# Sliding attention with V held still and turned back, and later weights for experts 5 to 8: one inference step of a hybrid encoder on one Trainium2 core

## The chip, the cores and the metric

The kernel runs on one core of one Trainium2 chip. The metric is the device time of one execution in microseconds (us), as a median over runs. Engines are called as the profile calls them: PE is the matmul engine (PEld its weight loads), DVE the vector engine, ACT the scalar engine, POOL GpSimd, SP the queue that issues most DMAs.

## The reference

One layer over 1024 prompt rows and 64 sample rows of width 1024. What matters here is the sliding attention and the expert layer:

```python
def sink_attention(q, k, v, bias, sinks):
    sc = einsum('...qhgd,...shd->...hgqs', q, k) * SCALE + bias
    m = maximum(max(sc, -1), sink)
    e = exp(sc - m)
    pr = e / (sum(e) + exp(sink - m))
    return einsum('...hgqs,...shd->...qhgd', pr, v)   # 8 query heads, 2 kv heads, 64 wide
...
e_idx, w_top = two best of the 8 experts in the best of 4 groups, row by row
hid = silu(h @ w_gate[e]) * (h @ w_up[e]) * weight
y = x + sum over the row's two experts of hid @ w_down[e]
```

## The kernel before

The rows are cut into nine tiles of 128 (the ninth holds the sample rows). The program runs through fixed stages: input projection, forgetting attention ("fox"), sliding attention, output projection with router, 32 experts, final norm. Each engine has its own instruction list, written out by hand; engines meet at semaphores, and a list never overtakes itself.

**Sliding attention** goes through 36 steps n: four pairs of query heads g, nine tiles i in each. A step handles two heads (one for each kv head). On PE, step n is: `strans(n)` (L1724) turns the probabilities of step n, `sqk(n + 2)` (L1689) makes the scores two steps ahead, `spv(n - 1)` (L1734) multiplies turned probabilities by V. In `spv` the probabilities, 128x128, are the operand that is held still, and V, 128x64, streams past; the result has rows on partitions and lands in bank 6, in one of two halves by parity. In the steps with i = 4, 6 and 8 of the first three pairs PE also turns queries of the next pair into bank 7 (`s_turn`, L1673: four tiles, four tiles, one tile); ACT and DVE then take the high half (`s_high`, L791) and the low half (`s_low`, L1162) out of that bank.

DVE's list in step n: `scopy(n)` (copy of turned probabilities), `smax(n + 2)` (row maximum of the scores), `snorm(n - 1)` (reciprocal L1197, then the product with the result L1201). ACT's: `sexp(n + 1)` (two exponentials), `scopy(n)`. In the steps n = 8, 11, ..., 29 ACT rounds a slice of the output weights (L841) and DVE takes its remainder (L1219), each at the end of the step.

```python
dve: scopy(n); smax(n + 2); snorm(n - 1)     # then s_low, then w_out_l, where due
pe.wait_ge(s["s_od"], n + 1)                 # spv(n), L1739: snorm(n - 1) done
```

**Experts.** The weights of an expert (three DMAs of 512 KB) go to one of eight slots. SP issues experts 0 and 1 (counted from 0) after the last `spv`, experts 2 to 6 when the output projection is done (L506 to L508), and expert 7 when the router's table is there. POOL gathers the rows of each expert from DRAM with an indirect DMA (`gather`, L581): it copies one column of the row numbers `ids` into `idx` (L583), then issues the DMA (L586). PE turns the gathered rows (L1858) when their semaphore `g_in` has come, then runs gate and up (L1865) and down (L1871).

Of the kernel before, what the change touches and what calls it, by code (L numbers as in the profile page):

```python
# [12 lines left out]
ACT = mybir.ActivationFunctionType  # L13
AX = mybir.AxisListType

P = 128
# [4 lines left out]
NT = NP_T + 1  # L21
SAMPLE = NP_T
NK = NT + PAST // P
DH = 64
NH = 8
# [8 lines left out]
TOK = NT * P  # L34
# [5 lines left out]
NSLOT = 8  # L40
# [5 lines left out]
def build(nc, t):  # L46

    ctx = ExitStack()
    with ctx:
# [51 lines left out]
        sprobT = [cut(big, at + u * 4 * P, 4 * P) for u in range(2)]  # L101
# [14 lines left out]
        ids = cut(big, at, 2 * NTILES).bitcast(I32)  # L116
# [34 lines left out]
        swa_t = swa[:, :].rearrange("p (t n) -> p t n", t=NT)  # L151
# [32 lines left out]
        oTs = cut(work, at, P)  # L184
        at += P
        assert at <= 6 * D
        skv, skv_at = sb_at("skv", [P, 2 * 2 * DH])
# [53 lines left out]
        ident, upto, ones = cf[:, 0:P], cf[:, P:2 * P], cf[:, 2 * P:3 * P]  # L241
# [83 lines left out]
        NW = 4 * NT  # L325
# [37 lines left out]
        def skeytile(i, b):  # L363

            return i - 1 + b if i < SAMPLE else [NT, SAMPLE][b]
# [4 lines left out]
        def _(sp):  # L370
# [133 lines left out]
                send_h(i, i % 2)  # L504

            sp.wait_ge(s["om_done"], NT)  # L506
            for k in range(2, NSLOT - 1):
                expert(k)  # L508
            sp.wait_ge(s["r_table"], 1)
            expert(NSLOT - 1)  # L510
# [54 lines left out]
        def _(pool):  # L565
# [15 lines left out]
            def gather(tt, k):  # L581

                pool.tensor_copy(idx[:, k:k + 1], ids[:, ds(tt * 2, 1)]).then_inc(s["idx_set"], 1)  # L583
                pool.wait_ge(s["idx_set"], tt + 1)
                pool.sem_inc(s["pool_went"], 1)
                pool.indirect_dma_start(  # L586
                    out=hg[k], out_offset=None, in_=h_dram,
                    in_offset=bass.IndirectOffsetOnAxis(ap=idx[:, k:k + 1], axis=0),
                    bounds_check=TOK - 1, oob_is_err=False).then_inc(g_in[k], 16)
# [20 lines left out]
                scatter(tt, k)  # L610

            for tt in range(4):
                gather(tt, tt)
            pool.wait_ge(s["gT_done"], 2)
            gather(4, 0)
            for tt in range(4):
# [39 lines left out]
        def _(act):  # L656
# [153 lines left out]
            def sexp(n):  # L810
                lo = P if n % NT == 0 else 0
                act.wait_ge(s["s_nm"], n + 1)
                if n >= 2:
                    act.wait_ge(s["s_pT"], 2 * (n - 1))
                if n >= 4:
                    act.wait_ge(s["s_od"], n - 2)
                for u in range(2):
                    act.activation(sprob[n % 2][:, u, lo:2 * P + 1], ps[n % 2][:, 512 * u + lo:512 * u + 2 * P + 1], ACT.Exp,  # L818
                                   bias=nm[:, 2 * (n % 2) + u:1 + 2 * (n % 2) + u],
                                   accum_out=rs[:, 2 * (n % 4) + u:1 + 2 * (n % 4) + u]).then_inc(s["s_exp"], 1)  # L820

            def scopy(n):
                lo = P if n % NT == 0 else 0
                act.wait_ge(s["s_pT"], 2 * n + 2)
                if n >= 2:
                    act.wait_ge(s["s_pv"], n - 1)
                act.activation(sprobT[n % 2][:, 2 * P + lo:4 * P], bank[5][:, lo:2 * P], ACT.Copy).then_inc(s["s_cps"], 1)

            sexp(0)
            for n in range(NW):  # L830
                g, i = n // NT, n % NT
                if n + 1 < NW:
                    sexp(n + 1)
                scopy(n)
                if i in S_AT and g < 3:
                    a, b = SSG[S_AT[i]]
                    s_high(6 + 3 * g + S_AT[i], a, b, 7, False, g * NT + b)
                if n in WO_AT:
                    act.wait_ge(s["w_out_in"], 16)
                    c = WO_AT.index(n)  # L840
                    act.activation(w_out_h[:, c, :], fox[:, c * D + w_out_at:(c + 1) * D + w_out_at], ACT.Copy).then_inc(s["wo_hi_set"], 1)  # L841


            def norm_o(i, u):
# [128 lines left out]
        def _(dve):  # L973
# [220 lines left out]
            def snorm(n):  # L1194
                g, i = n // NT, n % NT
                dve.wait_ge(s["s_exp"], 2 * n + 2)
                dve.reciprocal(rc[:, 2 * (n % 2):2 * (n % 2) + 2], rs[:, 2 * (n % 4):2 * (n % 4) + 2]).then_inc(s["s_rc"], 1)  # L1197
                dve.wait_ge(s["s_rc"], n + 1)
                dve.wait_ge(s["s_pv"], n + 1)
                o = o_all[:, i, :].rearrange("p (b g d) -> p b g d", g=4, d=DH)[:, 2:4, g, :]  # L1200
                dve.tensor_tensor(o, bank[6][:, (n % 2) * P:(n % 2) * P + P].rearrange("p (v d) -> p v d", v=2),  # L1201
                                  rc[:, 2 * (n % 2):2 * (n % 2) + 2, None].to_broadcast([P, 2, DH]), ALU.mult).then_inc(s["s_od"], 1)

            smax(0)
# [1 line left out]
            for n in range(NW):  # L1206
                g, i = n // NT, n % NT
                scopy(n)
                if n + 2 < NW:
                    smax(n + 2)  # L1210
                if n >= 1:
                    snorm(n - 1)
                if i in S_AT and g < 3:
                    a, b = SSG[S_AT[i]]
                    s_low(6 + 3 * g + S_AT[i], a, b, 7, False)
                if n in WO_AT:
                    c = WO_AT.index(n)
                    dve.wait_ge(s["wo_hi_set"], c + 1)
                    dve.tensor_tensor(w_out_l[:, c, :], fox[:, c * D + w_out_at:(c + 1) * D + w_out_at], w_out_h[:, c, :].bitcast(F32),  # L1219
                                      ALU.subtract).then_inc(s["wo_lo_set"], 1)  # L1220
            snorm(NW - 1)


# [273 lines left out]
        def _(pe):  # L1497
# [236 lines left out]
            def spv(n):  # L1734
                i = n % NT
                first = 1 if i == 0 else 0
                pe.wait_ge(s["s_cpv"], n + 1)
                pe.wait_ge(s["s_cps"], n + 1)
                pe.wait_ge(s["s_od"], n + 1)  # L1739
                for v in range(2):  # L1740
                    for b in range(first, 2):
                        m = skeytile(i, b)
                        val = swa_t[:, m, NH * DH + (2 + v) * DH:NH * DH + (3 + v) * DH] if m < NT else skv[:, (2 + v) * DH:(3 + v) * DH]
                        mm = pe.matmul(bank[6][:, (n % 2) * P + v * DH:(n % 2) * P + (v + 1) * DH],  # L1744
                                       sprobT[n % 2][:, (2 * v + b) * P:(2 * v + b + 1) * P], val, start=(b == first), stop=(b == 1))
                mm.then_inc(s["s_pv"], 1)

            sqk(0)
            sqk(1)
            for n in range(NW):  # L1750
                g, i = n // NT, n % NT
                strans(n)
                if n + 2 < NW:
                    sqk(n + 2)
                if n >= 1:
                    spv(n - 1)
                if i in S_AT and g < 3:
                    a, b = SSG[S_AT[i]]
                    pe.wait_ge(s["s_hi"], 6 + 3 * g + S_AT[i])
                    pe.wait_ge(s["s_lo"], 6 + 3 * g + S_AT[i])  # L1760
                    s_turn(7, False, g + 1, a, b)
            spv(NW - 1)


            def transpose_o(i, u):
# [224 lines left out]
```

## Time and profile before

| | |
|---|---|
| median of 3 runs | 957.94 us (957.83 to 959.48) |
| the profiled execution's own time | 959.17 us |
| its span, first to last instruction | 957.3 us |
| PE busy, in the span | 829.1 us (87%) |
| DVE, ACT, POOL busy | 459.7, 331.6, 82.9 us |
| sliding attention, about | 436 to 530 us of the span |
| start of the expert layer, about | 670 to 705 us of the span |
| experts | 705 to 905 us of the span |

All times inside the profile are counted from the span's start. A timeline row gives start, duration, engine, line, operation, output and inputs; a bracket says how long the engine sat idle before and what released it. The starts of PE rows follow each other closely when PE is the limit; the idle time of other engines then costs nothing.

### The profile page before, as it was taken

What the parts mean: (1) busy time and instruction counts of PE and PEld (TensorE: products, weight loads), DVE (VectorE), ACT (ScalarE), POOL (GpSimd) and SP (SyncE); (2) the same over time, 40 slices, a digit from 0 to 9 for tenths busy, and PEclk for the clock granted to TensorE, in tenths of its full rate; (3) what the DMA queues carried; (4) which work ended last, traced back from release to release, by engine and by line L of the source; (5) the groups of instructions that cost most, each with busy time, mean ns of one, the idle gap of its engine ahead of it and who ended that gap; (6) DMA issues with size and microseconds to landing.
All of it is one profiled execution on the core that took longest, in us unless ns stands there. A gap on an engine that the chain in (4) does not pass through costs nothing.

```text
span 957.3 us, 16435 instructions
## 1 busy us (share of the span) xinstructions
PE 829.1 (87%) x6131; PEld 716.0 (75%) x6131; DVE 459.7 (48%) x1142; ACT 331.6 (35%) x837; POOL 82.9 (9%) x138
## 2 busy tenths in 40 slices
PE   4999999999979889899999799999299999999500
PEld 3999999999957666677888588887276777777300
DVE  4731110111156656555776454663437555444377
ACT  5531111101146566655666343232022222222123
POOL 0000000000000000000000000000323334443100
PEclk9999999999979999999999799999589999999855
DMA  8211114110450411005000421120988999972195
GB/s 265 92 31 45 45 44 135 45 44 31 68 166 23 53 37 26 2 1 221 2 2 2 178 89 65 68 78 23 377 291 333 343 323 331 339 285 80 54 387 183
DMA packets 62498, 124.61 MB, mean 130 GB/s; under 512 B 13387, under 2 KB 34723, under 8 KB 62435
## 3 DMA queue, kind: packets, MB, share of 16 engines
q1 hardware_dynamic: 53219, 105.91, 32.9%
q0 software_dynamic: 9216, 17.85, 5.2%
q8 instruction: 41, 0.67, 0.3%
q14 instruction: 22, 0.18, 0.1%
HBM read 108.72 MB, written 30.73 MB: 146 GB/s over the span
## 4 chain that ended last, share of the span: by engine, by line
PE 75%; DVE 11%; ACT 5%; DMA 4%; issue 4%; SPq 0%; POOLq 0%; DVEq 0%; POOL 0%; ACTq 0%
PE ps L1517 34%; PE ps L1865 11%; PE ps L1871 5%; PE ps L1744 4%; PE ps L1858 3%; PE ps L1626 2%; DVE big L1124 2%; PE ps L1610 2%; PE ps L1720 2%; PE ps L1731 2%; PE ps L1641 2%; PE ps L1804 2%; ACT big L757 1%; DMA out_y_prompt<-big 1%; PE ps L1682 1%
## 5 line engine op out<-in xcount | busy, mean ns | idle before, releaser
L1517 PE MATMUL ps<-wg_hi,xl 128*128 128x256 f32 x576 | 163.4, 284 | 0.3 <-DVE wg_lo L996 0.3
L1517 PE MATMUL ps<-wg_hi,xh 128*128 128x256 f32 x576 | 163.0, 283 | 0.0
L1517 PE MATMUL ps<-wg_lo,xh 128*128 128x256 f32 x576 | 163.0, 283 | 0.0
L1517 PEld LDWEIGHTS ps<-wg_hi,xl 128*128 128x128 f32 x576 | 110.5, 192 | 0.5 <-issue 0.5
L1517 PEld LDWEIGHTS ps<-wg_lo,xh 128*128 128x128 f32 x576 | 110.6, 192 | 0.0
L1517 PEld LDWEIGHTS ps<-wg_hi,xh 128*128 128x128 f32 x576 | 110.5, 192 | 0.0
L1865 PEld LDWEIGHTS ps<-fox,work 128*128 128x128 f32 x320 | 60.6, 190 | 19.4 <-issue 12.2
L1865 PE MATMUL ps<-fox,work 128*128 128x256 f32 x320 | 72.5, 379 | 2.0 <-DVE work L1415 2.0
L1415 DVE COPY work<-ps 128x512 f32<-128x512 f32 x32 | 22.1, 692 | 94.8 <-PE ps L1858 94.7
L1000 DVE COPY fox<-ps 128x256 f32 (+1 forms) x27 | 11.4, 422 | 101.8 <-PE ps L1517 101.8
L1517 PE MATMUL ps<-w_out_h,oTl 128*128 128x512 f32 x144 | 58.9, 409 | 1.5 <-DVE oTl L1258 1.5
L757 ACT ACTIVATE big<-big,nm 128x384 f32<-128x384 f32 (+7 forms) x72 | 54.1, 752 | 12.2 <-DVE nm L1124 12.0
L1626 PE MATMUL ps<-cf,big 128*128 128x128 f32 x312 | 48.8, 283 | 10.5 <-ACT big L757 7.0
L1517 PE MATMUL ps<-w_out_h,oTh 128*128 128x512 f32 x144 | 57.3, 398 | 0.0
L1517 PE MATMUL ps<-w_out_l,oTh 128*128 128x512 f32 x144 | 57.1, 396 | 0.0
L1626 PEld LDWEIGHTS ps<-cf,big 128*128 128x128 f32 x312 | 35.4, 143 | 18.1 <-ACT big L757 11.9
L682 ACT ACTIVATE fox<-ps 128x256 f32 (+1 forms) x27 | 10.4, 387 | 109.2 <-PE ps L1517 109.2
L568 POOL IOTA swa<- 128x128 f32 x1 | 0.2, 233 | 529.4 <-DVE big L1201 529.4
L903 ACT ACTIVATE big<-ps 128x128 f32<-128x128 f32 x32 | 8.9, 278 | 96.9 <-PE ps L1865 96.9
L1000 DVE COPY swa<-ps 128x256 f32<-128x256 f32 x14 | 5.9, 425 | 68.5 <-PE ps L1517 68.5
L818 ACT ACTIVATE big<-ps,nm 128x257 f32<-128x257 f32 (+1 forms) x72 | 32.8, 464 | 16.0 <-DVE nm L1184 15.9
L1871 PE MATMUL ps<-fox,big 128*128 128x512 f32 x80 | 37.7, 594 | 0.4 <-ACT big L909 0.4
(295 smaller groups left out, 1770.1 us busy)
## 6 DMA issues: line engine op xcount, KB each, us to landing
fox<-in_w_gate SPq DMA_DIRECT2D x20, 512.0 KB, 4.6
fox<-in_w_up SPq DMA_DIRECT2D x20, 512.0 KB, 6.3
fox<-in_w_down SPq DMA_DIRECT2D x20, 512.0 KB, 6.5
work<-in_w_in SPq DMA_DIRECT2D x8, 1024.0 KB, 5.5
fox<-y_rows SPq DMA_DIRECT2D x16, 512.0 KB, 7.1
h_rows<-big SPq DMA_DIRECT2D x9, 512.0 KB, 2.7
work<-in_x_prompt SPq DMA_DIRECT2D x8, 512.0 KB, 4.6
fox<-in_w_out SPq DMA_DIRECT2D x1, 4096.0 KB, 14.0
```

The source lines that it names most:

```text
L757: act.activation(prob[u][:, 0:w], prob[u][:, 0:w], ACT.Exp, bias=nm[:, 2 * (n % 2) + u:2 * (n % 2) + u + 1], scale=-1.0, accum_out=rs[:, 2 ...
L818: act.activation(sprob[n % 2][:, u, lo:2 * P + 1], ps[n % 2][:, 512 * u + lo:512 * u + 2 * P + 1], ACT.Exp, bias=nm[:, 2 * (n % 2) + u:1 + ...
L1124: dve.tensor_tensor_reduce(prob[u][:, 0:w], ps[u][:, 0:w], cB[it % 2][u][:, at_:at_ + w], -1.0, 3.0e38, ALU.add, ALU.min, nm[:, 2 * (n % 2 ...
L1415: dve.tensor_copy(hgT[u][:, 4:8, :], bank[1].rearrange("p (c k) -> p c k", c=4)).then_inc(s["gT_cv"], 1)
L1517: mm = pe.matmul(out, xs[a](c), ws[b](c), start=(c + k == 0), stop=(c == C - 1 and k == 2))
L1610: mm = pe.matmul(ps[u][:, at_:at_ + (m1 - m0) * P], q, key, start=(k == 0 and at_ // 512 != own // 512), stop=(k == 2), skip_group_check=True)
L1626: mm = pe.transpose(bank[b][:, (m % 4) * P:(m % 4) * P + P], prob[u][:, m * P:(m + 1) * P], ident)
L1641: mm = pe.matmul(bank[6][u * DH:u * DH + DH, 0:P], v, probT[u][n % 2][:, b * P:(b + 1) * P], start=(b == 0), stop=(b == nblk[i] - 1), skip ...
L1744: mm = pe.matmul(bank[6][:, (n % 2) * P + v * DH:(n % 2) * P + (v + 1) * DH], sprobT[n % 2][:, (2 * v + b) * P:(2 * v + b + 1) * P], val, ...
L1858: mm = pe.transpose(bank[c // 4][:, (c % 4) * P:(c % 4) * P + P], src[:, c, :], ident)
L1865: mm = pe.matmul(bank[2 + u][:, 0:2 * FE].rearrange("p (m f) -> p m f", m=2), hgT[u][:, c, :], wv[:, c, :, :], start=(c == 0), stop=(c == ...
L1871: mm = pe.matmul(bank[4 + n], ex["hidT"][u], w[:, 2 * D + 512 * n:2 * D + 512 * n + 512], start=True, stop=True)
```

## The change

In sliding attention the operands of `spv` change places: V is held still, 64 columns wide, for the two kv heads in the two column halves of the array, and the turned probabilities stream past, 128 wide. The result comes out with its rows along the free axis, as 64 + 64 head columns on partitions, always at the front of bank 6. ACT copies it to `oTs` (`s_copy_o`), and PE turns it back into bank 7 (`sback`), where `snorm` now reads it. `snorm` runs one step later (n - 2 instead of n - 1 in step n). `sback(n - 2)` stands in PE's step n between `strans(n)` and `sqk(n + 2)`; it waits for `oTs`, for `snorm` of the step before it (`s_od`), and for the high and low halves of every query turn issued so far, since these use bank 7 too. `s_turn` in step n waits for `snorm(n - 2)`.

In the expert layer SP issues experts 2 and 3 as before, then waits for the first two gathers before it issues experts 4 to 7 (the fifth to the eighth). The first four gathers take their row numbers from `ids` without a copy.

```diff
@@ sync @@
-            for k in range(2, NSLOT - 1):
+            for k in range(2, 4):
+                expert(k)
+            for k in range(2):
+                sp.wait_ge(g_in[k], 16)
+            for k in range(4, NSLOT - 1):
                 expert(k)
@@ gpsimd @@
             for tt in range(4):
-                gather(tt, tt)
+                pool.sem_inc(s["idx_set"], 1)
+                pool.sem_inc(s["pool_went"], 1)
+                pool.indirect_dma_start(
+                    out=hg[tt], out_offset=None, in_=h_dram,
+                    in_offset=bass.IndirectOffsetOnAxis(ap=ids[:, 2 * tt:2 * tt + 1], axis=0),
+                    bounds_check=TOK - 1, oob_is_err=False).then_inc(g_in[tt], 16)
@@ scalar @@
+            def s_copy_o(n):
+                act.wait_ge(s["s_pv"], n + 1)
+                act.wait_ge(s["oN_done"], NF + n)
+                act.activation(oTs, bank[6][:, 0:P], ACT.Copy).then_inc(s["oT_cp"], 1)
...
                 scopy(n)
+                if n >= 1:
+                    s_copy_o(n - 1)
@@ vector @@
-                dve.wait_ge(s["s_pv"], n + 1)
+                dve.wait_ge(s["oN_done"], NF + n + 1)
...
-                if n >= 1:
-                    snorm(n - 1)
+                if n >= 2:
+                    snorm(n - 2)
@@ tensor @@
+                if n:
+                    pe.wait_ge(s["oT_cp"], NF + n)
+                for b in range(first, 2):
+                    m = skeytile(i, b)
+                    for v in range(2):
+                        val = ...
+                        mm = pe.matmul(bank[6][v * DH:v * DH + DH, 0:P], val, sprobT[n % 2][:, (2 * v + b) * P:(2 * v + b + 1) * P],
+                                       start=(b == first), stop=(b == 1), skip_group_check=True)
+                mm.then_inc(s["s_pv"], 1)
+            def sback(n):
+                sides = 6 + sum(m % NT in S_AT and m // NT < 3 for m in range(min(n + 2, NW)))
+                pe.wait_ge(s["oT_cp"], NF + n + 1)
                 pe.wait_ge(s["s_od"], n + 1)
+                pe.wait_ge(s["s_hi"], sides)
+                pe.wait_ge(s["s_lo"], sides)
+                pe.transpose(bank[7][:, 0:P], oTs, ident).then_inc(s["oN_done"], 1)
...
                 strans(n)
+                if n >= 2:
+                    sback(n - 2)
                 if n + 2 < NW:
                     sqk(n + 2)
                 if n >= 1:
                     spv(n - 1)
                 if i in S_AT and g < 3:
+                    pe.wait_ge(s["s_od"], n)
```

PE's list in a step with a query turn, before (L1731 turns probabilities, L1704 to L1720 make scores, L1744 is the product with V, L1682 the query turn):

```order
L1731 MATMUL ps<-cf,big 128x128 x4
L1704 MATMUL ps<-cb 128x256 x2
L1706 MATMUL ps<-sinkp,cb 128x1 x2
L1720 MATMUL ps<-skl,sqh 128x256 x2
L1720 MATMUL ps<-swa_h,sql 128x256 x2
L1720 MATMUL ps<-swa_h,sqh 128x256 x2
L1744 MATMUL ps<-swa,big 128x64 x4
L1682 MATMUL ps<-cf,swa 64x128 x8
```

The same step of the changed kernel (L1750, L1723 to L1739, L1764 and L1701 are the four groups above, L1775 is `sback`):

```order
L1750 MATMUL ps<-cf,big 128x128 x4
L1775 MATMUL ps<-cf,work 128x128
L1723 MATMUL ps<-cb 128x256 x2
L1725 MATMUL ps<-sinkp,cb 128x1 x2
L1739 MATMUL ps<-skl,sqh 128x256 x2
L1739 MATMUL ps<-swa_h,sql 128x256 x2
L1739 MATMUL ps<-swa_h,sqh 128x256 x2
L1764 MATMUL ps<-big,swa 64x128 x4
L1701 MATMUL ps<-cf,swa 64x128 x8
```

The turn back stands ahead of the scores of step n + 2, so whatever it waits for, these scores wait for as well.

POOL's list at the first gathers, before (L583 is the copy of the row numbers, L586 the indirect DMA):

```order
L583 COPY big<-big 128x1
L586 DMA work<-h_rows,big 128x1024
L583 COPY big<-big 128x1
L586 DMA work<-h_rows,big 128x1024
L583 COPY big<-big 128x1
L586 DMA fox<-h_rows,big 128x1024
```

And in the changed kernel (L619 are the new gathers, L587 and L590 the old pair for the fifth):

```order
L619 DMA work<-h_rows,big 128x1024 x2
L619 DMA fox<-h_rows,big 128x1024
L619 DMA g<-h_rows,big 128x1024
L587 COPY big<-big 128x1
L590 DMA work<-h_rows,big 128x1024
```

Four copies are gone from between the first gathers; the order of SP's DMAs is the same, and only a wait is added between two of them.

## Rows read from the trace of the kernel before

**Rows 1.** Busy time by stretch: end of fox attention, then sliding attention.

```profile
core 0: us, PE busy (x) PEld busy (x) DVE busy (x) ACT busy (x) POOL busy (x), PEclk, DMA share, GB/s
427.00:437.00 10.00, 8.12 (x103) 6.15 (x102) 4.53 (x14) 3.92 (x10) 0.00 (x0) 1.00 0.56 192
441.00:530.00 89.00, 85.62 (x860) 76.67 (x858) 59.37 (x158) 55.87 (x192) 0.12 (x1) 1.00 0.06 21
```

**Rows 2.** Timeline of a plain step of sliding attention, PE and DVE.

```profile
444.52 0.38 PE L1704 MATMUL ps<-cb 128*128 128x256 bf16 x2
...
446.35 0.61 PE L1731 MATMUL ps<-cf,big 128*128 128x128 f32 x4
...
446.80 0.38 PE L1704 MATMUL ps<-cb 128*128 128x256 bf16 x2
...
447.68 1.10 PE L1744 MATMUL ps<-swa,big 128*128 128x64 f32 x8
447.79 0.69 DVE L1184 TENSOR_REDUCE nm<-ps 128x2 f32<-128x514 f32 x1 [0.55 <-PE ps L1720]
448.40 0.16 DVE L1197 RECIPROCAL rc<-rs 128x2 f32<-128x2 f32 x1
```

**Rows 3.** Costliest groups by line: V held still and turned back, in fox attention.

```profile
L1641 PE MATMUL ps<-big,fox 128*64 128x128 f32 x296 | 20.3, 280 | 0.0
L1651 PE MATMUL ps<-cf,work 128*128 128x128 f32 x36 | 11.6, 321 | 7.5 <-DVE kl L1093 5.7 <-DVE ql L1085 0.9 <-ACT work L771 0.8
```

**Rows 4.** Timeline of fox attention's last step: copy, reciprocal, product, PE's next work.

```profile
430.47 0.28 ACT L771 ACTIVATE work<-ps 128x128 f32<-128x128 f32 x1 [1.23 <-PE ps L1641]
...
431.16 0.17 DVE L1137 RECIPROCAL rc<-rs 128x2 f32<-128x2 f32 x1 [1.02 <-PE ps L1651]
431.36 0.29 DVE L1139 TENSOR_TENSOR big<-ps,rc 128x128 f32<-128x128 f32 x1
...
431.71 0.66 PE L1678 MATMUL ps<-cf,swa 128*128 128x128 f32 x4 [0.58 <-DVE big L1139]
```

**Rows 5.** Timeline of a step with a query turn of four tiles.

```profile
448.72 1.09 PE L1682 MATMUL ps<-cf,swa 128*64 128x128 f32 x16
...
450.23 0.38 PE L1704 MATMUL ps<-cb 128*128 128x256 bf16 x2
...
450.49 0.69 DVE L1167 SCALAR_TENSOR_TENSOR sql<-ps,sqh 128x512 fp32r<-128x512 f32 x1 [1.30 <-ACT sqh L798]
```

**Rows 6.** Timeline of a step with a slice of the output weights.

```profile
514.26 1.06 ACT L841 ACTIVATE w_out_h<-fox 128x1024 fp32r<-128x1024 f32 x1
...
515.49 1.21 DVE L1219 TENSOR_TENSOR w_out_l<-fox,w_out_h 128x1024 fp32r<-128x1024 f32 x1
...
516.62 0.41 DVE L1192 COPY big<-ps 128x256 f32<-128x256 f32 x1
```

**Rows 7.** Timeline of the last tile of a head pair and the two steps after it.

```profile
458.31 0.38 PE L1704 MATMUL ps<-cb 128*128 128x256 bf16 x2
...
460.25 0.44 PE L1682 MATMUL ps<-cf,swa 128*64 128x128 f32 x4
...
461.04 0.29 DVE L1167 SCALAR_TENSOR_TENSOR sql<-ps,sqh 128x128 fp32r<-128x128 f32 x1 [0.33 <-ACT sqh L798]
...
465.90 0.38 PE L1704 MATMUL ps<-cb 128*128 128x256 bf16 x2
```

**Rows 8.** Timeline of the first gather: row numbers ready, DMA issued, PE begins.

```profile
685.55 0.22 DVE L1330 SCALAR_TENSOR_TENSOR big<-ps,work 128x64 int32<-128x64 f32 x1
...
687.13 1.20 POOL L586 DMA_INDIRECT work<-h_rows,big  x1 [1.03 <-issue]
...
694.74 0.48 PE L1858 MATMUL ps<-cf,work 128*128 128x128 f32 x1 [9.47 <-DMA work<-h_rows,big]
```

**Rows 9.** Indirect DMAs of L600 (scatter, same size), 874 to 910 us: issue to landing.

```profile
DMA to landing us min/median/max: 3.2/3.2/3.2
```

**Rows 10.** Busy time by stretch, as in rows 1, when the first gather is issued.

```profile
684.00:686.00 2.00, 0.56 (x6) 0.36 (x6) 1.11 (x6) 0.00 (x0) 0.09 (x1) 0.50 1.04 412
```

**Rows 11.** Timeline: PE's gate and up product for the fifth expert begins.

```profile
724.40 0.89 PE L1865 MATMUL ps<-fox,work 128*128 128x256 f32 x3 [1.02 <-DVE work L1415]
```

More of the change, by code:

```diff
@@ L841, in _ @@
                     act.activation(w_out_h[:, c, :], fox[:, c * D + w_out_at:(c + 1) * D + w_out_at], ACT.Copy).then_inc(s["wo_hi_set"], 1)
+            s_copy_o(NW - 1)
             def norm_o(i, u):
@@ L1198, in snorm @@
                 dve.wait_ge(s["s_rc"], n + 1)
-                dve.wait_ge(s["s_pv"], n + 1)
+                dve.wait_ge(s["oN_done"], NF + n + 1)
                 o = o_all[:, i, :].rearrange("p (b g d) -> p b g d", g=4, d=DH)[:, 2:4, g, :]
-                dve.tensor_tensor(o, bank[6][:, (n % 2) * P:(n % 2) * P + P].rearrange("p (v d) -> p v d", v=2),
+                dve.tensor_tensor(o, bank[7][:, 0:P].rearrange("p (v d) -> p v d", v=2),
                                   rc[:, 2 * (n % 2):2 * (n % 2) + 2, None].to_broadcast([P, 2, DH]), ALU.mult).then_inc(s["s_od"], 1)
@@ L1220, in _ @@
                                       ALU.subtract).then_inc(s["wo_lo_set"], 1)
+            snorm(NW - 2)
             snorm(NW - 1)
@@ L1738, in spv @@
                 pe.wait_ge(s["s_cps"], n + 1)
-                pe.wait_ge(s["s_od"], n + 1)
[L1740 to L1746, printed above, removed]
+                if n:
[3 more added lines that the diff above has]
+                    for v in range(2):
+                        val = swa_t[:, m, NH * DH + (2 + v) * DH:NH * DH + (3 + v) * DH] if m < NT else skv[:, (2 + v) * DH:(3 + v) * DH]
+                        mm = pe.matmul(bank[6][v * DH:v * DH + DH, 0:P], val, sprobT[n % 2][:, (2 * v + b) * P:(2 * v + b + 1) * P],
[4 more added lines that the diff above has]
+                pe.wait_ge(s["oT_cp"], NF + n + 1)
+                pe.wait_ge(s["s_od"], n + 1)
+                pe.wait_ge(s["s_hi"], sides)
+                pe.wait_ge(s["s_lo"], sides)
+                pe.transpose(bank[7][:, 0:P], oTs, ident).then_inc(s["oN_done"], 1)
             sqk(0)
@@ L1761, in _ @@
                     s_turn(7, False, g + 1, a, b)
+            sback(NW - 2)
             spv(NW - 1)
+            sback(NW - 1)
             def transpose_o(i, u):
```

## The prediction

> **What bounds the kernel now.** I read the busy time by stretch first, for the two places that the change touches. In sliding attention PE is busy 85.6 of 89 us at a granted clock of 1.00 [rows 1], DVE 59 and ACT 56: PE is the limit. The timeline of a plain step shows how: its scores begin at 444.52 and those of the next step at 446.80, so a step is 2.28 us, and turned probabilities (446.35), scores (446.80) and the product with V (447.68) follow each other without idle time [rows 2]. DVE has room: its row maximum starts when the scores end and is followed by the reciprocal and the product, all off PE's path today.
>
> At the start of the expert layer nobody computes. The row numbers are ready at 685.77 (685.55 + 0.22), the first gather is issued at 687.13, and PE begins with its rows at 694.74, after 9.47 us of idling [rows 8]. Meanwhile the DMA engines are full (share 1.04, 412 GB/s) [rows 10] with weights that SP issued ahead of the gather.
>
> **The change, part by part.**
>
> *PE's own work in a step gets shorter.* The eight narrow products take 0.95 us now: the step's 2.28 less the 1.33 from 446.35 to 447.68 [rows 2]. With V held still fox attention pays 20.3 us for 296 such instructions, 0.069 each [rows 3], so eight take 0.55. The turn back adds 0.11, a quarter of the 0.45 that four turns take from 446.35 to 446.80 [rows 2]. That makes 2.28 - 0.95 + 0.55 + 0.11 = 1.99 us. The product with V and the query turn, of different width, start 1.04 apart where the product alone needs 0.95 [rows 2, 5]: changing the width costs 0.09, so 1.99 to 2.08. The Trainium skill (TensorEngine Tiling (Array Packing), Key Properties) says that changing the tiling mode drains the engine, which speaks against mixing 64-wide and 128-wide work in each step; the rows show no more than the 0.09 just named, and since PE is not what will bound the step, sum and chances are the same with it.
>
> *But a new loop closes around PE and DVE, and I take it to be the bound.* `sback` of one step must wait until `snorm` has read bank 7 from the step before, and on DVE that `snorm` stands behind the row maximum of the very scores that PE makes after the previous `sback`. From the first score matmul: row maximum starts at 0.99 (447.79 - 446.80), the reciprocal at 1.60 (448.40) [rows 2], the product 0.20 later, taking 0.29, and PE goes on 0.06 after it (431.16, 431.36 + 0.29, 431.71) [rows 4]: 2.15 us; then the turn back, 0.11, and the next scores: **2.26 us a step**, against 2.28 before. All that PE saves it waits away. This is not hidden behind anything: the scores are queued behind `sback` on PE, and row maximum, exponentials and turned probabilities of two steps ahead hang on them. The same loop delays ACT's exponentials, which wait for `s_od` too, by about 0.5 us; ACT's list has that much room.
>
> *A query turn now sits in that loop twice.* `s_turn` waits for `snorm(n - 2)`, so it starts at 2.15. Its low half ends 2.46 us after the turn starts (450.49 + 0.69 - 448.72) [rows 5], and the next `sback` waits for that: 2.15 + 2.46 + 0.06 + 0.11 = 4.78 us from scores to scores, against 3.43 now (450.23 - 446.80) [rows 2, 5]. Six such steps: 6 x 1.35 = **+8.1 us**. Fox attention already has this pattern and pays for it: of the 7.5 us that PE idled ahead of its turns back, 6.6 were the low halves of L1093 and L1085 [rows 3].
>
> *A slice of the output weights sits in it too.* ACT rounds the slice after `s_copy_o`: scores 0.88, product 0.55 and some 0.1 to its end, 0.05 to ACT, copy 0.28 [rows 2 to 4], say 1.87; then 1.06, and DVE's remainder from about 2.98 holds DVE for 1.13 (516.62 - 515.49) [rows 6]. Then copy 0.33 (0.41 less the overlap of 0.08 that a DVE instruction has with the next), row maximum 0.61, 0.20, 0.29, 0.06, 0.11: 5.71 us for two steps instead of 4.56. Five slices in plain steps or beside turns: 5 x 1.15 = **+5.8 us**.
>
> *The end of a head pair has both.* Now 7.59 us pass from 458.31 to 465.90, over three steps [rows 7]. After: turn at 2.15, low half done 1.08 later (461.04 + 0.29 - 460.25), so the next scores at 3.40; the slice's rounding starts about when the low half does, 2.94, and ends at 4.00; remainder from 4.05 to 5.18; half-width copy about 0.2; then 0.61 + 0.20 + 0.29 + 0.06 + 0.11 gives 6.65, and one more plain step 8.91. Three ends: 3 x 1.32 = **+4.0 us**.
>
> The other steps give 0.02 each, -0.3 in all. At the stage's end a copy and a turn are added one after the other, about 0.28 + 0.32 [rows 3, 4], and two products get 0.4 shorter: nothing. Sum for sliding attention: 8.1 + 5.8 + 4.0 - 0.3 = **+17.6 us**. Bounds: if each of the fourteen events costs 0.3 less, +13.4; if every handover from DVE takes 0.15 instead of 0.06, 36 x 0.09 more, +20.8.
>
> *The first gather.* With only experts 2 and 3 ahead of it (3.1 MB, 7.7 us at 412 GB/s) the DMA engines are empty when it is issued. Issue to PE's start is 7.6 us now [rows 8]. An uncontended gather is nowhere in the trace; the nearest row is the scatter of the same size when no weights are moving, 3.2 us [rows 9]. Bounds are 7.6, if the weights don't matter, and 3.2; I take 3.2, since the full DMA engines [rows 10] are the one difference. Without the copy the issue moves up by 0 to 1.36 us (685.77 to 687.13) [rows 8]; I take 0.3, since the indirect DMA still has to be prepared on POOL. Together **-4.7 us**, and all of it counts, as PE, ACT and DVE wait for nothing else.
>
> *The later weights.* SP now stops until the second gather, about 692. Queued behind are 6.3 MB for experts 4 to 7, 15.3 us at 412 GB/s, so expert 4 is there before 700 and expert 7 at about 708; all three waits on weights come later (the fifth expert's first product was at 724.40 [rows 11], some 5 us earlier in the new count). Nothing.
>
> **Sum.** Against the profiled execution's 959.17: + 17.6 - 4.7 = 972.1. Its time lies 1.23 above the median, so the median becomes 957.94 + 12.9 = 970.8 us.
>
> **The rivals.**
>
> *PE stays the bound (9 in 100).* If the loop has slack that I don't see, because DVE hands bank 7 back earlier than its list suggests, the step falls to 2.08: 36 x 0.20 = -7.2, and with the gather 957.94 - 7.2 - 4.7 = 946.0. It decides as soon as `snorm` ends before PE is through with `strans`, 1.9 us after the first score matmul instead of 2.09. For it: DVE is idle a third of the stage. Against it: idling in front of a row maximum is no room behind it. The Trainium skill (TensorEngine Tiling (Array Packing), When to Use Tiling) advises exactly this swap of held and streamed operand with two column tiles when the streamed side is 64 wide, for up to twice the speed; the rows of fox attention agree on the instruction (0.069 us), and the forecast differs on what then bounds the step.
>
> *Half of it (6 in 100).* The turns and slices catch up in the plain steps, and the stage costs 5 us: 958.2.
>
> *The gather doesn't care about the weights (11 in 100)*, so that the second part does not do what it says: only the 0.3 is won, 975.2. For it: nothing in the trace shows a gather on empty DMA engines.
>
> *The clock falls in sliding attention (4 in 100).* PE now waits in pieces of up to 1.1 us, about a fifth of the stage. At the end of fox attention it was busy 8.12 of 10 us and was granted 1.00 [rows 1]; before 686 us, mostly idle, 0.50 (the 1.2 GHz level) [rows 10]. If one stretch of ten microseconds fell to that level, PE's 2.0 us of work in a step would be 4.0, above the loop's 2.26, so some 40% of the stretch is lost: about 975. The Trainium skill (TensorE: Matmul & The Clock Gate, HAM oscillation) warns of gaps between groups of matmuls; its cases were waits of several microseconds, and the row at 8.12 of 10 speaks against it here.
>
> **How the numbers follow.** The forecast has 70 in 100 and by its own bounds reaches from 957.94 + 13.4 - 5.8 = 965.5 to 957.94 + 20.8 = 978.7. From 961 to 980 the range takes in the gather rival and the clock, and leaves out PE as the bound and most of the half case. About 0.2% (1.9 us) can be told from no change: faster 0.10, same 0.05, slower 0.85.
>
> **What would show it.** Right: the row maximum of one step ends, and within half a microsecond `snorm` and then `sback` follow, step after step; PE busy in sliding attention drops from 96% to about 80%, and idle time ahead of L1775 is put down to DVE's product L1219 and low half L1185; the stage lasts some 107 us. The first indirect DMA lands in 3 to 4 us. Wrong: plain steps under 2.15 us, or a first gather that still takes 7.

## The result and the profile after

The changed kernel takes **970.88 us** (median of 4 runs, 969.51 to 973.96) against 957.88 us before (4 runs, 956.70 to 959.48): a ratio of 1.0147, 95% interval 1.0121 to 1.0174. The two medians are 13.0 us apart. The ratio on record is not their quotient, which is 1.0136 and lies inside the interval; by the interval the change costs 11.6 to 16.7 us. The prediction was 970.8, with 0.85 on slower. The profiled execution took 969.51 us, with a span of 967.7 us.

The view of busy time by stretch shows sliding attention in the changed kernel, first the window of [rows 1], then the longer stage:

```profile
core 0: us, PE busy (x) PEld busy (x) DVE busy (x) ACT busy (x) POOL busy (x), PEclk, DMA share, GB/s
441.00:530.00 89.00, 69.91 (x754) 52.84 (x756) 50.84 (x127) 52.61 (x184) 0.00 (x0) 1.00 0.05 18
441.00:545.00 104.00, 83.10 (x885) 62.39 (x887) 59.99 (x154) 62.07 (x218) 0.00 (x0) 1.00 0.04 16
```

PE was busy 96% of the window before [rows 1]; now it is 83.10 of 104, 80%, and the granted clock is still 1.00. No other engine took over: DVE and ACT are busy less than 60%. When no engine is busy throughout, a chain of handovers is the first suspect. The timeline of a plain step and of one with a query turn (PE, DVE and one copy of ACT, other rows left out) shows which:

```profile
444.19 0.38 PE L1723 MATMUL ps<-cb 128*128 128x256 bf16 x2
...
445.08 0.66 PE L1764 MATMUL ps<-big,swa 128*64 128x128 f32 x8
445.19 0.69 DVE L1202 TENSOR_REDUCE nm<-ps 128x2 f32<-128x514 f32 x1 [0.91 <-PE ps L1739]
...
445.67 0.65 PE L1750 MATMUL ps<-cf,big 128*128 128x128 f32 x4
445.78 0.28 ACT L842 ACTIVATE work<-ps 128x128 f32<-128x128 f32 x1 [0.42 <-PE ps L1764]
445.80 0.16 DVE L1215 RECIPROCAL rc<-rs 128x2 f32<-128x2 f32 x1
445.99 0.29 DVE L1219 TENSOR_TENSOR big<-ps,rc 128x128 f32<-128x128 f32 x1
...
446.38 0.30 PE L1775 MATMUL ps<-cf,work 128*128 128x128 f32 x1
...
446.52 0.38 PE L1723 MATMUL ps<-cb 128*128 128x256 bf16 x2
...
448.67 1.09 PE L1701 MATMUL ps<-cf,swa 128*64 128x128 f32 x16 [0.59 <-DVE big L1219]
...
450.44 0.69 DVE L1185 SCALAR_TENSOR_TENSOR sql<-ps,sqh 128x512 fp32r<-128x512 f32 x1 [1.83 <-ACT sqh L807]
...
451.27 0.30 PE L1775 MATMUL ps<-cf,work 128*128 128x128 f32 x1 [0.93 <-DVE sql L1185]
...
451.41 0.38 PE L1723 MATMUL ps<-cb 128*128 128x256 bf16 x2
```

Read it as a relay. Scores at 444.19; the row maximum 1.00 later; reciprocal 0.61 after that; product 0.19 after that, lasting 0.29; then PE's turn back L1775, and only behind it the next scores at 446.52. The step is 2.33 us, where it was 2.28 [rows 2]. ACT's copy, which the turn back waits for as well, ends at 446.06, 0.22 before the product does (446.28), so it is not what holds the turn back. The second half is the step with a query turn: turn L1701 waits for the product, DVE's low half L1185 waits for ACT's high half, the turn back waits 0.93 us for L1185, and the next scores begin 4.89 us after the last ones (446.52 to 451.41), before 3.43 [rows 2, 5]. The waits (engine, line and what it waited for, where "issue" is nothing that the profile shows; us in total, times, longest) from 430 to 550 us add these up:

```profile
PEld ps L1775 <- issue: 11.9, 15, 1.1
PEld ps L1701 <- DVE big L1219: 9.0, 9, 1.6
ACT big L827 <- DVE big L1219: 8.7, 9, 1.3
PE ps L1775 <- DVE sql L1185: 6.8, 9, 0.9
...
DVE w_out_l L1237 <- ACT w_out_h L858: 5.7, 8, 0.8
PEld ps L1775 <- ACT work L842: 5.6, 16, 0.6
```

The costly waits of PE stand at the turn back or at the query turn, and DVE waits for ACT in each of the eight slices. The last row puts 16 of the turn back's waits down to ACT's copy; in the step above that copy was done in time, and the run with the product first, below, which leaves the copy as it is, settles it. The stage, from its first scores to the start of DVE's last product, lasted 93.84 us before (435.67 to 529.51) and 110.99 after (435.24 to 546.23): **+17.15**.

At the start of the expert layer, the timeline of the changed kernel answers to [rows 8]:

```profile
703.47 0.23 DVE L1349 SCALAR_TENSOR_TENSOR big<-ps,work 128x64 int32<-128x64 f32 x1
...
704.79 1.18 POOL L619 DMA_INDIRECT work<-h_rows,big  x1 [14.18 <-issue]
706.28 0.99 POOL L619 DMA_INDIRECT work<-h_rows,big  x1 [0.31 <-issue]
...
709.22 1.97 PE L1892 MATMUL ps<-cf,work 128*128 128x128 f32 x8 [6.03 <-DMA work<-h_rows,big]
```

From the row numbers (703.70) to the issue 1.09 us pass, before 1.36; from the issue to PE 4.43, before 7.61 [rows 8]. That is 3.45 us won. But the row numbers themselves came 17.92 us later than before, and at the last norm the delay was still 16.50 (L1250 at 669.08 before, L1269 at 685.58 after). The missing 1.42 us are in these rows of the timeline just ahead:

```profile
686.99 1.84 POOL L578 MEMSET work<- 128x1024 f32 x2 [140.04 <-DVE big L1269]
...
687.48 3.17 DVE L1316 TENSOR_SCALAR work<-cr,work 128x32 f32<-128x32 f32 x1
...
689.66 0.96 POOL L578 MEMSET g<- 128x1024 f32 x1
...
698.16 0.24 DVE L1316 TENSOR_SCALAR work<-cr,work 128x32 f32<-128x32 f32 x1
```

The same small instruction takes 0.24 us at its next turn and 3.17 here: it ends at 690.65, 0.03 after the last memset (689.66 + 0.96). I had not looked for that. It is not a fixed cost: in the seven other traces with the memsets on POOL, the kernel before and runs one to five and seven below, the tail from the start of the last norm to the start of the row numbers is 16.47 to 16.49 us, and only in this one 17.89.

To PE's last matmul the two profiled executions are 13.7 us apart (901.07 and 914.79). From there to DVE's last work, in the final norm, it is 53.0 us before and 49.6 after. In the ten experiments below, which leave it alone, it is 49.4 to 51.8, so the profiled execution of before was the odd one there; the medians, 13.0 apart, go with the 13.7.

### The profile page after: what moved, and what is told of

It is laid out like the page before. It is cut to its first block, busy times and chain, and to the rows that moved or that the text cites. A ratio compares the mean times of both kernels' runs of the same rounds, so it can differ in the third digit from the quotient of the medians.

```text
span 967.7 us, 16651 instructions
## 1 busy us (share of the span) xinstructions
PE 825.1 (85%) x6167; PEld 700.4 (72%) x6167; DVE 462.4 (48%) x1142; ACT 341.1 (35%) x873; POOL 81.8 (8%) x134
## 4 chain that ended last, share of the span: by engine, by line
PE 71%; DVE 13%; ACT 6%; issue 5%; DMA 3%; SPq 0%; POOLq 0%; DVEq 0%; ACTq 0%
PE ps L1536 33%; PE ps L1899 11%; PE ps L1905 5%; PE ps L1892 3%; PE ps L1645 2%; DVE big L1142 2%; PE ps L1629 2%; PE ps L1660 2%; PE ps L1838 2%; PE ps L1739 2%; ACT big L766 1%; PE ps L1750 1%; PE ps L1764 1%; DVE big L1504 1%; PE ps L1701 1%
## 5 line engine op out<-in xcount | busy, mean ns | idle before, releaser
L1899 PEld LDWEIGHTS ps<-fox,work 128*128 128x128 f32 x320 | 60.6, 190 | 19.4 <-issue 12.2
## 6 DMA issues: line engine op xcount, KB each, us to landing
fox<-in_w_up SPq DMA_DIRECT2D x20, 512.0 KB, 12.2
```

Source lines behind the costliest of these rows:

```text
L1899: mm = pe.matmul(bank[2 + u][:, 0:2 * FE].rearrange("p (m f) -> p m f", m=2), hgT[u][:, c, :], wv[:, c, :, :], start=(c == 0), stop=(c == ...
```

## The experiments

My theory: in sliding attention the relay just shown is the limit, with query turns and output-weight slices inside it; at the experts the weights ahead of the gather were what slowed it. The rivals: PE's own work became dearer (two column tiles, one turn more), and the copies on POOL, not the weights, slowed the gather. Each run was timed beside runs of the kernel before on the same chip, and its ratio is to those. Differences in us are between medians. The medians of before lay between 956.14 and 957.88 us in the four groups of runs, so a difference between two groups is good to a microsecond or two; where a finer one matters it is read from the traces.

**Sliding attention alone.** The expert layer as before.

```diff
-            for k in range(2, 4):
+            for k in range(2, NSLOT - 1):
                 expert(k)
-            for k in range(2):
-                sp.wait_ge(g_in[k], 16)
-            for k in range(4, NSLOT - 1):
-                expert(k)
...
+                gather(tt, tt)
```

> The sliding attention of the change, with the expert layer as it was before (all weights issued at once, row numbers copied). My theory is that the stage of sliding attention alone costs 16.7 us (what the trace of the changed kernel shows at the last product of the stage) and that the gather's part gives 3.5 back: 957.9 + 16.7 = 974.6 us, so 3 to 5 us above the changed kernel. The rival is that the new order of the weights also costs something later on; then this kernel is no slower than the changed one, 971 us or less.

Measured: 972.92 us, ratio 1.0181 (1.0167 to 1.0194) to 956.97, so +16.0. The stage lasted 110.96 us (434.68 to 545.64), as in the changed kernel. The loss is in the stage, and the new order of the weights adds none. The distance to the changed kernel is 2.0, under the 3 to 5 expected: here the row numbers come 16.47 us after the start of the last norm, as before (669.08 to 685.55), in the changed kernel 17.89.

**Experts alone, and the wait alone.** The kernel before with SP's wait and the direct row numbers (as in the diff of the change), and with SP's wait only, shown here.

```diff
-            for k in range(2, NSLOT - 1):
+            for k in range(2, 4):
                 expert(k)
+            for k in range(2):
+                sp.wait_ge(g_in[k], 16)
+            for k in range(4, NSLOT - 1):
+                expert(k)
```

> The kernel before with only the second part of the change: experts 4 to 7 wait for the first two gathers, and the first four gathers take their row numbers without a copy. My theory: issue to first product falls from 7.6 to about 4.4 us and the issue comes 0.3 earlier, 957.9 - 3.5 = 954.4 us, and no product waits for a weight later. Rival: the wait only moves the queue, and a product of the fifth to eighth expert waits for its weights instead: 957 us or more, with idle time of PE ahead of those products put down to a weight DMA.

> The kernel before with only SP's wait for the first two gathers; the copies of the row numbers stay. My theory (the weights ahead of the gather fill the DMA engines): issue to first product about 4.4 us, and nearly all of the gain, 954.4 to 955 us. Rival (the weights do not matter, the copies on POOL did): issue to first product still 7 us or more, 957.6 us.

Measured: 952.83 us, 0.9967 (0.9948 to 0.9986), and 953.94 us, 0.9975 (0.9966 to 0.9985). So the wait alone brings 3.0 us and both together 4.1, the second a little more than the 3.5 expected; the intervals (1.4 to 3.3 and 1.3 to 5.0 us) overlap, so the times don't tell the two runs apart, only the traces do. The timeline of the run with the wait only:

```profile
686.85 1.20 POOL L590 DMA_INDIRECT work<-h_rows,big  x1 [1.03 <-issue]
...
691.52 1.97 PE L1862 MATMUL ps<-cf,work 128*128 128x128 f32 x8 [6.53 <-DMA work<-h_rows,big]
```

Issue to PE is 4.67 us with the copies still there, 4.48 without them (685.58 to 690.06), where it was 7.61: the weights were the cause. The copies cost some tenths, 0.26 before the issue and 0.19 behind it. In the run with both parts PE waited for no weights from 700 to 890 us: the only wait listed there is the one for the DVE rows that it has in the kernel before as well.

**Product first.** Two entries of DVE's list change places; PE's list is the same.

```diff
-                if n + 2 < NW:
-                    smax(n + 2)
                 if n >= 2:
                     snorm(n - 2)
+                if n + 2 < NW:
+                    smax(n + 2)
```

> The changed kernel with two entries of DVE's list exchanged in each step: the product of step n - 2 stands ahead of the row maximum of step n + 2. No instruction is added or taken away, and PE's list is the same. My theory (the loop scores, row maximum, reciprocal, product, turn back, scores sets the step): the turn back no longer waits for a row maximum, a plain step falls from 2.33 to PE's own 2.0 to 2.1 us, and by my model of the stage, built from the durations in the trace, it lasts about 6 us longer than before instead of 16.7: 960 us. What stays is the wait for the low halves of the query turns and for the slices of the output weights. Rival (PE's own work has become dearer, through the two column tiles or the turn back): the step stays at 2.3 us and the time at 970 us.

Measured: 957.88 us, ratio 1.0010 (0.9999 to 1.0022). This exchange alone takes 13.0 us off the changed kernel, 12.2 of it in the stage. The timeline of a plain step there:

```profile
443.95 0.38 PE L1723 MATMUL ps<-cb 128*128 128x256 bf16 x2
...
444.34 0.29 DVE L1219 TENSOR_TENSOR big<-ps,rc 128x128 f32<-128x128 f32 x1
...
444.95 0.69 DVE L1202 TENSOR_REDUCE nm<-ps 128x2 f32<-128x514 f32 x1 [0.32 <-PE ps L1739]
...
445.43 0.66 PE L1750 MATMUL ps<-cf,big 128*128 128x128 f32 x4
...
445.92 0.28 PE L1775 MATMUL ps<-cf,work 128*128 128x128 f32 x1
446.04 0.38 PE L1723 MATMUL ps<-cb 128*128 128x256 bf16 x2
```

Scores to scores is now 2.09 us. The product (444.34) runs beside the scores instead of behind their row maximum, and the turn back finds bank 7 free: it follows the turned probabilities after 0.49 us (445.43 to 445.92), in the changed kernel after 0.71 (445.67 to 446.38). ACT's copy stands where it stood. So the relay was the limit, PE's own step is 2.09, just above the 1.99 to 2.08 foreseen, and the rival falls. The stage is 98.82 us, 4.98 above before (6 expected).

**Slices one step later.** The changed kernel, DVE's remainder of a slice moved.

```diff
-                if n in WO_AT:
-                    c = WO_AT.index(n)
+                if n - 1 in WO_AT:
+                    c = WO_AT.index(n - 1)
```

> The changed kernel, with DVE's remainder of an output-weight slice (L1237) one step later, so that DVE no longer waits for ACT's rounding of the same step; nothing is added or left out. My theory: the eight slices cost the changed kernel time because rounding and remainder follow each other inside the loop; by my model of the stage 6 us of it go, 965 us. Rival: the remainder's own 1.13 us on DVE is what counts, wherever it stands; then the time stays within 1.5 us of the changed kernel's, 969.5 to 971 us.

Measured: 964.55 us, ratio 1.0069 (1.0051 to 1.0087), 6.3 below the changed kernel. The stage is 105.81 us, 5.2 shorter; another 1.4 is the router's tail, which here takes 16.48 us from norm to row numbers again. The step behind a plain slice fell from 3.31 to 2.33 us, and the wait for ACT's rounding in front of L1237 is gone from the list of waits. So it was the wait of DVE for ACT inside the loop that cost, not the 1.2 us of work: DVE has those to spare.

**Zeros on ACT.** The changed kernel with the areas of the gathered rows set to zero by ACT (the two waits in front of the loop move with it, not shown).

```diff
-            for k in range(4):
-                pool.memset(hg[k], 0.0).then_inc(s["hg_set"], 1)
...
+            for k in range(4):
+                act.activation(hg[k], o_all[:, 0, :], ACT.Copy, scale=0.0).then_inc(s["hg_set"], 1)
```

> The changed kernel, with the four areas for gathered rows set to zero by ACT (a copy times 0) instead of POOL. Theory: in the changed kernel's profile one small DVE instruction of the router's tail (L1316) took 3.17 us and ended within 0.03 us of POOL's last memset; other shapes of it take 0.24. If the memsets hold DVE up, that instruction takes 0.24 us, the row numbers are ready 2.9 us earlier after the norm of the last tile, and the time falls to about 968 us. Rival: the weight transfers that begin there hold it up, or it is chance; then nothing changes, 971 us.

Measured: 968.91 us, ratio 1.0115 (1.0092 to 1.0138), 2.0 below the changed kernel. The two intervals overlap, so the time alone would not show it. The instruction in question, now L1315, takes 0.24 us again:

```profile
687.09 1.28 DVE L1268 SCALAR_TENSOR_TENSOR big<-big,st,g 128x1024 f32<-128x1024 f32 x1
...
688.99 0.24 DVE L1315 TENSOR_SCALAR work<-cr,work 128x32 f32<-128x32 f32 x1
...
702.06 0.23 DVE L1348 SCALAR_TENSOR_TENSOR big<-ps,work 128x64 int32<-128x64 f32 x1
```

From the start of the norm to the start of the row numbers 14.97 us pass, against 16.47 before and 17.89 in the changed kernel. Weights start there as in the changed kernel, so they don't hold DVE up; the memsets do. The three runs below with the zeros on ACT have 14.95 to 14.96, so in the kernel before the memsets cost 1.5 us too. Of the 2.9 us that the tail gave here, 0.9 went again in the trace: one step of sliding attention took 0.88 us longer than in the changed kernel, and why is open.

**Product first and turn back behind the scores; then all edits.** The first run adds to the exchange on DVE this one on PE, the second also the slices one step later and the zeros on ACT:

```diff
-                if n >= 2:
-                    sback(n - 2)
                 if n + 2 < NW:
                     sqk(n + 2)
+                if n >= 2:
+                    sback(n - 2)
```

> The changed kernel with the product ahead of the row maximum on DVE, as in the run of that name, and on PE the turn back behind the scores of step n + 2 instead of ahead of them; no instruction is added or taken away. Theory: what is left of the cost with the product first is the wait of the turn back for the low half of a query turn (0.93 us six times, 0.43 three times, in that run's waits); behind the scores it has 0.9 us more time, so of some 6.8 us about 5 go: 953 us. Rival: the wait then stands in front of the next product with V, or ACT's list becomes the limit, and the time stays at 957 to 958 us.

> The changed kernel with all four edits: product first, turn back behind the scores, remainder of a slice one step later, zeros from ACT. Theory: with both loops open PE is the limit again, at 2.0 to 2.1 us a step; by my model sliding attention is then 4.5 us shorter than before the change, the first gather gives its 4.1 us, and the zeros on ACT about 1.6 to 2.9: 946 to 947 us. Rival: ACT, with a copy more in each step, becomes the limit of the stage; then the stage is as long as before and the time 951 us.

Measured: 956.30 us, ratio 0.9994 (0.9978 to 1.0009), and 948.57 us, 0.9910 (0.9891 to 0.9930). Both miss, the first by more: 1.6 us came where 5 were expected, and with all edits the stage is 92.96 us, 0.9 below before where 4.5 were expected. The steps with a query turn are short, as meant (the first 3.19 us, with the product first alone 4.06), but the plain ones went up again. The timeline of one in the first of the two runs:

```profile
465.18 0.38 PE L1723 MATMUL ps<-cb 128*128 128x256 bf16 x2
...
466.07 0.33 PE L1775 MATMUL ps<-cf,work 128*128 128x128 f32 x1
466.33 0.66 PE L1764 MATMUL ps<-big,swa 128*64 128x128 f32 x8
466.92 0.66 PE L1750 MATMUL ps<-cf,big 128*128 128x128 f32 x4
467.41 0.38 PE L1723 MATMUL ps<-cb 128*128 128x256 bf16 x2
```

The step is 2.23 us without a gap that any wait explains. The turn back has a slot of 0.26 us here (466.07 to 466.33); with the product first alone it had 0.12 (445.92 to 446.04). The rest of the step is 1.97 us in both, so the place of the turn back costs 0.14. The sizes behind MATMUL suggest why: the last scores run in tiles of 64x128, the turn back in 128x128, the product with V in 128x64, so PE changes its tiling once more per step.

**Turn back late only after query turns.** All edits, but in 25 steps the turn back stays ahead of the scores, next to the turned probabilities of its own shape.

```diff
+                late = n >= 1 and (n - 1) % NT in S_AT and (n - 1) // NT < 3
-                if n >= 2:
+                if n >= 2 and not late:
                     sback(n - 2)
                 if n + 2 < NW:
                     sqk(n + 2)
+                if n >= 2 and late:
+                    sback(n - 2)
```

> As the run with all four edits, but the turn back stands behind the scores only in the nine steps after a query turn, and ahead of them in the others. Theory: what ate the expected gain of the late turn back is PE's own time. Between the scores (64x128 tiles) and the product with V (128x64) the 128x128 turn back takes a slot of 0.26 us, ahead of the scores, behind the turned probabilities of its own shape, 0.12; so a plain step is 2.23 us there and 2.09 here. 27 steps at 0.14 are 3.8 us: 944.8 us. Rival: ACT or DVE sets the step of about 2.2 us in the run with all four edits; then the time stays at 948 to 949 us.

> The kernel before with the second part of the change (weights after the first gathers, no copies) and the zeros on ACT; sliding attention as before. Theory: the memsets cost the router's tail about 1.5 us here (its instructions of 0.24 us took 0.49, 1.03, 0.90 and 0.77), so 952.8 - 1.5 = 951.3 us. Rival: no difference, 952.8 us. Beside the other run of this pair it tells what a repaired sliding attention gains by itself: 6 us by the theory, nothing or less if V held still brings nothing.

Measured: **944.33 us**, ratio 0.9884 (0.9869 to 0.9899), and 950.00 us, 0.9937 (0.9923 to 0.9950). The first is the fastest kernel here, 11.8 us under the runs of before beside it. Its plain step:

```profile
444.56 0.38 PE L1722 MATMUL ps<-cb 128*128 128x256 bf16 x2
...
445.45 0.66 PE L1763 MATMUL ps<-big,swa 128*64 128x128 f32 x8
446.04 0.66 PE L1749 MATMUL ps<-cf,big 128*128 128x128 f32 x4
446.53 0.28 PE L1774 MATMUL ps<-cf,work 128*128 128x128 f32 x1
446.65 0.38 PE L1722 MATMUL ps<-cb 128*128 128x256 bf16 x2
```

That is 2.09 us again, so ACT or DVE as the limit is out. The stage lasts 89.15 us (435.84 to 524.99), 4.7 less than before and 3.8 less than with all edits. The expectation reckons with 27 steps, but of the 34 turns back inside the loop nine are late and 25 move: 3.5 us at 0.14, and 0.15 each by the stage. (The medians of the two runs, on different chips, are 4.2 apart; by the ratios it would be 2.5.) The second run of the pair, which came out 1.3 us below what was expected, keeps the old sliding attention and is 5.7 us slower than the first: V held still does pay here, with the product first, the slices later and the turn back well placed. A place for the turned-back result apart from bank 7 should cut the loop as well. All eight banks have a use in this stage, but the half of bank 6 that the kernel before used for odd steps is free now; it was not tried.

## Why the prediction was right

The direction, the size and the mechanism were right; that the time was hit within 0.1 us is luck, as the sum at the end of this section shows. By its own steps:

*The plain step.* Forecast 2.26 us from the relay, measured 2.33. The links: row maximum after 1.00 (0.99), then 0.61 (0.61), 0.19 (0.20), 0.29 (0.29), handover to PE 0.10 (0.06), slot of the turn back 0.14 (0.11). The last two had been taken from other places, a handover in fox attention and a quarter of four turns in a row; together they were 0.07 too small.

*The parts of the stage*, from the starts of the scores of all 36 steps in both traces: the six query turns of four tiles cost 1.45 each, 8.7 us (forecast 8.1); the slices 1.04 three times and 0.71 twice, 4.5 us (5.8), probably since beside a query turn the slice partly waits while the low half is waited for anyway; the ends of a head pair 1.29, 1.29 and 1.33, 3.9 us (4.0); the other steps +0.1 (-0.3); the stage's end -0.1 (0). Sum +17.15, forecast +17.6. That these parts are what the prediction said, and not a dearer PE, is shown by the runs with the product first and with the slices later. Of the signs that were named, the order of the links, PE at 80% and the waits for L1185 came. Waits for the product L1219 are listed in front of the query turn L1701, but hardly in front of L1775 (0.3 us): there the profile names ACT's copy, which the rows above show to have been done. The 107 us for the stage seem to count from 441 us, the start of the window in [rows 1] (89 + 17.6); from the first scores it is 111.

*The first gather.* Forecast -4.7, measured -3.45 in the trace (-4.1 between medians of the run with that part alone). The term that was mis-sized is the landing on empty DMA engines: 3.2, taken from a scatter [rows 9], where issue to PE is 4.3 to 4.7 us in every run with the wait; the sign of a landing in 3 to 4 us did not come. The issue was 0.27 earlier, as the 0.3 said. That the full DMA engines [rows 10] were the cause is shown by the run with the wait alone. The collision has moved rather than gone: the fifth gather, issued at 712.32, now shares the engines with the weights that SP let go and lands 8.9 us later, before 6.3. Nobody waits for it: PE turns its rows 13 us after they land.

*The later weights.* Nothing, as forecast.

*What was not in the sum:* about -0.65 up to the last norm (16.50 where the stage gives 17.15), of which 0.43 by an earlier start of the stage; the router's tail, +1.42, which none of the seven other traces with those memsets shows; and about -0.9 between the first expert (+14.48) and the fifth (737.93 against 724.40 [rows 11], +13.53). The granted clock is higher from 682.5 to 743.5 us in the changed kernel (0.78) than from 669 to 730 before (0.72); that this is the whole cause was not tested. So the profiled pair, forecast at +12.9, comes to 13.7 at PE's last matmul: the stage's -0.45, the -0.65 ahead of the norm, the gather's +1.25, the tail's +1.42, this -0.9 and +0.2 in the other experts. The 0.7 between 13.7 and 13.0 lies in the final norm and in which runs the medians fall on. Errors of up to 1.4 us with both signs add up to less than one, and the interval of the measured change, 11.6 to 16.7 us, is much wider than the 0.1 us of the hit.

*The rivals.* PE stays the bound: out, but one exchange on DVE makes its step true (2.09 us where it had 2.08). Its condition, that the product ends before PE is through with the turned probabilities, is just what that exchange brings. Its time is another matter: with the exchange alone the kernel took 957.88 us, since query turns and slices still waited, and that the best run, with three more edits, came to 944.33, near its 946.0, is chance. Half of it: out, the stage lost 17.15 us and not 5. The gather that doesn't care: out, by the wait alone. The clock: 1.00 throughout sliding attention with PE 80% busy.

## What to carry to other kernels

When a change makes the busiest engine's own work shorter, write down the loop that its new handover closes, and follow the order of the list on every engine in it: here the same instructions took 13 us less when two entries of DVE's list changed places. DVE's idle time helped only once the instruction that PE waits for stood ahead of DVE's own wait for the scores, not behind it. And when transfers of several sizes share the DMA engines, put the small one that everybody waits for first: one wait on SP brought 3 us.

## What the runs showed of the hardware

*A turn back between matmuls of other tile sizes took 0.14 us more than one next to its own size.* The same transpose has a slot of 0.12 us behind other 128x128 work, and 0.26 between 64x128 and 128x64 tiles; moving 25 of them shortened the stage by 3.8 us. That the change of tiling is what costs was not tested apart from the place, and the price isn't the same everywhere: the product with V in 128x64 tiles also adds one change to each step, and there the step came to 2.09 us where the prediction's sum without a change was 1.99, close to the 0.09 that it took for one. The Trainium skill (TensorEngine Tiling (Array Packing), Key Properties) says that changing the tiling mode drains the engine; the 0.14 us fit that, the draining itself is not in the traces.

*A memset on POOL stops some DVE instructions until it ends, and several memsets in a row can pass a waiting one.* The timelines of POOL and of DVE before the change:

```profile
670.49 1.88 POOL L574 MEMSET work<- 128x1024 f32 x2 [140.26 <-DVE big L1250]
672.31 0.95 POOL L574 MEMSET fox<- 128x1024 f32 x1
673.20 1.00 POOL L574 MEMSET g<- 128x1024 f32 x1
```

```profile
670.98 0.50 DVE L1297 TENSOR_SCALAR work<-cr,work 128x32 f32<-128x32 f32 x1
...
672.26 1.03 DVE L1301 TENSOR_SCALAR work<-cr,work 128x32 f32<-128x32 f32 x1
672.41 0.90 DVE L1302 TENSOR_SCALAR work<-cr,work 128x32 f32<-128x32 f32 x1
...
673.45 0.77 DVE L1305 CAST swa<-work 128x2 f32<-128x2 uint32 x1
```

These take 0.24, 0.24, 0.23 and 0.15 us at their next turn. L1297 ends at 671.48, about when the first memset is through (670.49 and some 0.95). L1301 begins 0.1 us before the second one ends (672.37), is passed by the third and ends with it, as L1302 does (673.29 and 673.31, the memset 673.26). L1305 ends with the fourth (674.22 and 674.20). In the changed kernel one instruction waited through the rest of one memset and three more, 3.17 us. Other DVE instructions ran at their usual length meanwhile. The Trainium skill (SBUF — State Buffer, SBUF: two separate sides) describes a port pair that DVE and POOL share under an exclusive lock, held for a whole instruction; the ends above, 0.02 to 0.05 us behind those of the memsets, agree with it. The lock itself is not in the trace; what was shown is that the delay goes when the memsets leave POOL.
